# Eight delta-rule heads: from eight turns to nine overlapped ones, with a smaller set of tile products, and conditional row loads for the experts

**Trace summary.** How to read it: one execution, slowest core, us unless ns; L and a number is a source line. 1 busy time by engine, 2 the same in 40 slices (tenths; PEclk the granted TensorE clock), 3 DMA queues, 4 the chain that set the end, 5 groups by cost and what they waited for, 6 DMA issues and landing times. The chain is left out here.

```text
span 7408.5 us, 54996 instructions
## 1 busy us (share of the span) xinstructions
PE 5757.4 (78%) x20581; PEld 3242.3 (44%) x20581; DVE 2624.5 (35%) x5578; ACT 1202.3 (16%) x2352; POOL 593.5 (8%) x607
## 2 busy tenths in 40 slices
PE   6957586787667866989867777777788967899998
PEld 2433232333333322535336656556644545554443
DVE  0053111103521111000026666666624876444333
ACT  0042000102300010000013333333300123100000
POOL 0000000000000000000001111111100011112111
PEclk9968698897778878999977777777779988999999
DMA  5112387121126825221310000000034356997775
GB/s 176 68 38 71 136 327 280 66 102 41 63 86 274 322 97 199 82 99 57 102 28 13 20 20 20 20 20 18 14 119 105 90 152 192 261 254 264 280 282 195
DMA packets 448603, 936.14 MB, mean 126 GB/s; under 512 B 58194, under 2 KB 231250, under 8 KB 426066
## 3 DMA queue, kind: packets, MB, share of 16 engines
q1 hardware_dynamic: 368450, 718.70, 29.1%
q0 software_dynamic: 41472, 151.01, 6.1%
q10 hardware_dynamic: 38416, 62.92, 2.3%
HBM read 881.13 MB, written 152.06 MB: 139 GB/s over the span
## 5 line engine op out<-in xcount | busy, mean ns | idle before, releaser
L293 PE MATMUL PS<-HT,W 128*128 128x512 f32 x1792 | 797.2, 605 | 95.6 <-PEq L109 95.6
L2668 PE MATMUL PS<-HT,UT 128*128 128x384 f32 x2048 | 684.5, 495 | 14.6 <-DVE UT L2800 14.6
L2700 PE MATMUL PS<-W,room 128*128 128x512 f32 x1536 | 661.1, 593 | 3.3 <-DVE room L2881 3.3
L293 PEld LDWEIGHTS PS<-HT,W 128*128 128x128 f32 x1792 | 347.7, 195 | 526.4 <-issue 524.8
L315 DVE COPY stage<-PS 128x512 f32<-128x512 f32 (+1 forms) x102 | 63.6, 623 | 1391.7 <-PE PS L293 954.5
L2668 PEld LDWEIGHTS PS<-HT,UT 128*128 128x128 f32 x2048 | 396.7, 195 | 288.3 <-issue 19.0
L1120 PE MATMUL PS<-W,XT 128*64 128x512 f32 x1536 | 395.3, 674 | 124.4 <-issue 124.4
L2700 PEld LDWEIGHTS PS<-W,room 128*128 128x128 f32 x1536 | 292.4, 190 | 371.8 <-issue 371.8
L290 PE MATMUL PS<-W,HT 128*128 128x512 f32 x896 | 396.5, 605 | 34.7 <-PEq L109 34.7
L230 PE MATMUL PS<-ident,xn 128*128 128x128 f32 x240 | 52.4, 389 | 322.5 <-DVE xn L215 322.5
L326 ACT ACTIVATE stage<-PS 128x512 f32<-128x512 f32 x102 | 70.9, 695 | 1395.5 <-PE PS L293 952.2
(11 more groups left out here) (495 smaller groups left out, 8894.5 us busy)
## 6 DMA issues: line engine op xcount, KB each, us to landing
W<-in_w_exp_gate SPq DMA_DIRECT2D x96, 1024.0 KB
W<-in_w_exp_up SPq DMA_DIRECT2D x96, 1024.0 KB
WD<-in_w_exp_down SPq DMA_DIRECT2D x96, 1024.0 KB
W<-in_w_in SPq DMA_DIRECT2D x42, 2048.0 KB
W<-in_expert_u SPq DMA_DIRECT2D x512, 128.0 KB, 8.6
W<-in_expert_v SPq DMA_DIRECT2D x32, 2048.0 KB, 8.9
XB<-XS ACTq DMA_DIRECT2D x48, 512.0 KB, 7.4
YS<-YB ACTq DMA_DIRECT2D x48, 512.0 KB, 7.1
```

The lines of the kernel that those rows point to most:

```text
L293: t = pe.matmul(ps, c.W[n][:, d, m * P:(m + 1) * P], h[:, d, 0:width], start=(d == 0), stop=(d == ND - 1))
L2668: t = pe.matmul(c.PS[e % 2][:, 0:self.DENSE], self.UT[e % self.AHEAD][:, d, :], c.HT[:, d, P:S], start=(d == 0), stop=(d == ND - 1))
L2700: t = pe.matmul(c.PS[2 * tt + col][:], self.GE[n % 3][:, q, (tt - 1) * P:tt * P], self.V[n % 2][:, q, col * BANK:(col + 1) * BANK], start= ...
```

**Starting point.**

| what | before |
|---|---|
| median of three runs (lowest to highest) | 7397.65 us (7394.42 to 7403.03) |
| the profiled execution's own time, and its span | 7410.2 us, 7408.5 us |
| TensorE matmul busy in the span | 5757.4 us (78%), 20,581 instructions |
| VectorE busy | 2624.5 us (35%) |
| ScalarE busy | 1202.3 us (16%) |
| GpSimd busy | 593.5 us (8%) |
| from about 3,878 to 5,426 us: VectorE busy, granted TensorE clock | 980.5 us of 1,548, 0.74 |

**Computes.**

```python
def _gdn_chunked(q, k, v, g, beta, s0):        # one direction, chunks of 64
    gc = jnp.cumsum(g, axis=-1)
    decay = where(incl, exp(where(incl, gc_i - gc_j, 0)), 0)
    m = where(strict, einsum('bhnid,bhnjd->bhnij', k * beta, k) * decay, 0)
    a = m + eye
    sol = triangular_solve(a, [v * beta, k * beta * exp(gc)], lower, unit_diagonal)
    u, w = sol
    qk = einsum('bhnid,bhnjd->bhnij', q, k) * decay
    q_dec, k_dec, tot = q * exp(gc), k * exp(gc[-1] - gc), exp(gc[-1])
    def step(S, xs):                           # 12 chunks, one after the other
        v_new = u_c - w_c @ S
        o_c = qd_c @ S + qk_c @ v_new
        S = tot_c * S + kd_c^T @ v_new
    ...
# q and k of a head: silu(conv of 3 taps), then divided by their l2 norm
# o = rmsnorm(o_forward + o_backward) * silu(gate)

# first block, per layer: 32 experts, top 2 of 512 tokens, blocks of rows
xs = concatenate([t, zeros])[slot_tok].reshape(n_blk, MOE_BLOCK, D)
ys = map(lambda xb, e: (silu(xb @ w_gate[e]) * (xb @ w_up[e])) @ w_down[e], (xs, blk_e))
```

**Patch.**

- The heads run in nine turns. Turn h holds the tiles and the linear head of head h, the state chain and norm of head h - 1 (`late_...`), and the preparation of head h + 1, all interleaved from the start. What two heads need at once has two buffers; some of these lie in the tile of X, which is stored to DRAM before the heads and loaded again after them.
- There are two slots for tiles in place of three.
- A tile keeps one of the two triangles by products; VectorE transposes it (in blocks of 32 x 32) to get the other. The four products that spread the gates become one of 512 columns, the four that multiply the keys become one of 256. With these, 43 products of a tile become 29.
- The chain's products share one PSUM bank, and the two directions share their semaphores.
- In the expert blocks, the rows of a block over the first 32 are loaded under a condition that ScalarE's queue reads from SBUF, from the fourth block of the program on.

The core of the diff:

```diff
+    def held(self, n):
+
+        o = self.blocks[n] - N_EXPERTS
+        if o < 0:
+            return {}
+        return dict(cond=self.c.a.value_load(self.R.some[0:1, ds(o, 1)], min_val=0, max_val=1))
+
     def load_rows(self, n):
-        self.c.a.dma_start(self.XB[n % 3][:], self.XS[ds(self.blocks[n] * ROWS, P), :]).then_inc(*self.c.xb_in[n % 3].up())
+        kw = self.held(n) if n > 2 else {}
+        self.c.a.dma_start(self.XB[n % 3][:], self.XS[ds(self.blocks[n] * ROWS, P), :],
+                           **kw).then_inc(*self.c.xb_in[n % 3].up())
...
-SLOTS = 3
+SLOTS = 2
...
-    VECTOR = "gates spread md cut triangle sub1 sub2 sub3 sub4 sub5"
+    VECTOR = "gates spread md cut triangle turn0 sub1 turn1 sub2 turn2 sub3 turn3 sub4 turn4 sub5"
...
+        self.KROWS = [[c.W[0][:, i, :] for i in range(NA)], [spare[:, i * BANK:(i + 1) * BANK] for i in range(NA)]]
+        self.WU = [[x.rearrange("p (a f) -> p a f", a=4) for x in rows] for rows in self.KROWS]
...
-                v.tensor_scalar(GBC[:, d, :], c.ones[:], c.g_log[:, i, col[d]], None, ALU.mult)
-                t = v.tensor_scalar(GBC[:, 2 + d, :], c.ones[:], c.beta[:, i, col[d]], None, ALU.mult)
+                v.tensor_scalar(GBC[:, d, :], c.CS[:, d, :], c.g_log[:, i, col[d]], None, ALU.mult)
+                t = v.tensor_scalar(GBC[:, 2 + d, :], c.ident[:], c.beta[:, i, col[d]], None, ALU.mult)
...
                 gcol = c.gsum[:, i, col[d]]
-                v.tensor_scalar(DD[:, d, :], gcb[:, d, :], gcol, 0.0, ALU.subtract, ALU.max)
                 v.tensor_scalar(DD[:, 2 + d, :], gcb[:, d, :], gcol, 0.0, ALU.subtract, ALU.min)
...
-            v.tensor_tensor(MD, self.four(ps[:]), DD, ALU.mult).then_inc(*ve.up("md"))
+            v.tensor_tensor(MD[:, 2:4, :], bb, DD[:, 2:4, :], ALU.mult).then_inc(*ve.up("md"))
...
-            v.tensor_tensor(TU, MD, self.LM0, ALU.mult).then_inc(*ve.up("cut"))
+            A, B = TU[:, 0:2, :], TU[:, 2:4, :]
+            flat = lambda x: x.rearrange("p a f -> p (a f)")
+            v.tensor_tensor(B, MD[:, 2:4, :], c.LM[:, 0, :, :], ALU.mult).then_inc(*ve.up("cut"))
             yield
             v.wait_ge(*ve.at("cut", r))
-            v.tensor_tensor(TU, c.ident[:].unsqueeze(1).to_broadcast([P, 4, P]), TU,
-                            ALU.subtract).then_inc(*ve.up("triangle"))
+            v.tensor_tensor(B, c.ident[:].unsqueeze(1).to_broadcast([P, 2, P]), B, ALU.subtract).then_inc(*ve.up("triangle"))
             for lv in range(1, LEVELS):
                 yield
+                v.wait_ge(*ve.at(f"sub{lv - 1}" if lv > 1 else "triangle", r))
+                src, dst = (A, B) if lv > 1 else (B, A)
+                v.transpose(flat(dst), flat(src)).then_inc(*ve.up(f"turn{lv - 1}"))
                 yield
                 yield
                 yield
                 v.wait_ge(*te.at(f"t{lv}", r))
-                o = 0 if lv < LEVELS - 1 else 2
-                v.tensor_tensor(TU[:, o:4, :], TU[:, o:4, :], self.four(ps[:, o * P:4 * P]),
-                                ALU.subtract).then_inc(*ve.up(f"sub{lv}"))
+                v.wait_ge(*ve.at(f"turn{lv - 1}", r))
+                x = A if lv < LEVELS - 1 else B
+                v.tensor_tensor(x, x, bb, ALU.subtract).then_inc(*ve.up(f"sub{lv}"))
...
-            a.activation(DD[:, 0:2, :], DD[:, 0:2, :], ACT.Exp, scale=-1.0)
...
-            for d in range(2):
-                pe.matmul(ps[:, d * P:(d + 1) * P], GBC[:, d, :], c.CS[:, d, :], start=True, stop=True)
-                t = pe.matmul(ps[:, (2 + d) * P:(3 + d) * P], GBC[:, 2 + d, :], c.ident[:], start=True, stop=True)
-            t.then_inc(*te.up("sums"))
+            pe.matmul(ps[:], c.ones[:], GBC.rearrange("p a f -> p (a f)"), start=True, stop=True).then_inc(*te.up("sums"))
             yield
             yield
             pe.wait_ge(*ve.at("spread", r))
             pe.wait_ge(*sc.at("eg", r))
-            for d in range(2):
-                pe.matmul(ps[:, d * P:(d + 1) * P], KT2[:, d, :], kt, start=True, stop=True)
-                t = pe.matmul(ps[:, (2 + d) * P:(3 + d) * P], kt, KT2[:, d, :], start=True, stop=True)
-            t.then_inc(*te.up("products"))
+            pe.matmul(ps[:, 2 * P:4 * P], kt, KT2.rearrange("p a f -> p (a f)"), start=True,
+                      stop=True).then_inc(*te.up("products"))
...
                 pe.wait_ge(*po.at(f"nl{lv}", r))
-                pe.wait_ge(*ve.at(f"sub{lv - 1}" if lv > 1 else "triangle", r))
+                pe.wait_ge(*ve.at(f"sub{lv - 1}" if lv > 1 else "turn0", r))
                 for d in range(2):
                     t = pe.matmul(ps[:, d * P:(d + 1) * P], NL[(lv - 1) % 2][:, d, :], TU[:, d, :], start=True, stop=True)
                 t.then_inc(*te.up(f"y{lv}"))
                 yield
                 yield
                 pe.wait_ge(*sc.at(f"y{lv}", r))
+                pe.wait_ge(*ve.at(f"turn{lv - 1}", r))
                 for d in range(2):
-                    if lv < LEVELS - 1:
-                        pe.matmul(ps[:, d * P:(d + 1) * P], TU[:, 2 + d, :], YS[:, d, :], start=True, stop=True)
-                    t = pe.matmul(ps[:, (2 + d) * P:(3 + d) * P], YS[:, d, :], TU[:, 2 + d, :], start=True, stop=True)
+                    ab = (TU[:, 2 + d, :], YS[:, d, :])
+                    ab = ab if lv < LEVELS - 1 else ab[::-1]
+                    t = pe.matmul(ps[:, (2 + d) * P:(3 + d) * P], *ab, start=True, stop=True)
                 t.then_inc(*te.up(f"t{lv}"))
...
+    def tiles_of(self, tile):
         yield from in_turns([self.tiles(tile, slot) for slot in range(SLOTS)])
...
+    def late_vector(self, h):
+        c, v, s, p = self.c, self.c.v, self.s, h % 2
+        WU, TS = self.WU[p], self.TS[p]
         for d in range(2):
             t = v.memset(self.ST[d][0][:], 0.0)
         t.then_inc(s.zeroed, 1)
         for k in range(NCH):
+            v.wait_ge(s.probed, k + 1)
             for d in range(2):
                 i, half = ORDER[d][k]
                 lo, hi = half * CHUNK, (half + 1) * CHUNK
+                if k > OUT_FROM + 1:
+                    v.wait_ge(s.mixed[d], k - OUT_FROM - 1)
+                t = v.tensor_tensor(self.VN[d][k % 2][lo:hi, :], WU[i][lo:hi, 2 + d, :],
+                                    c.PS[2][lo:hi, d * P:(d + 1) * P], ALU.subtract)
+            t.then_inc(s.fresh, 1)
+            yield
+            v.wait_ge(s.updated, 2 * k + 2)
+            for d in range(2):
+                i, half = ORDER[d][k]
                 if k > OUT_FROM:
                     v.wait_ge(s.mixed[d], k - OUT_FROM)
+                t = v.scalar_tensor_tensor(out=self.ST[d][1 - k % 2][:], in0=self.ST[d][k % 2][:],
+                                           scalar=TS[:, i, d, half:half + 1], in1=c.PS[2][:, (2 + d) * P:(3 + d) * P],
+                                           op0=ALU.mult, op1=ALU.add)
+            t.then_inc(s.carried, 1)
+            yield
+        ot, ya, sq, *tmp = self.KROWS[p]
...
+    def late_pe(self, h):
+        c, pe, s, p = self.c, self.c.pe, self.s, h % 2
+        WU, KD, QD, QK = self.WU[p], self.KD[p], self.QD[p], self.QK[p]
         pe.wait_ge(s.zeroed, 1)
         first = True
         for k in range(NCH):
+            if k:
+                pe.wait_ge(s.carried, k)
             for d in range(2):
                 i, half = ORDER[d][k]
                 lo, hi = half * CHUNK, (half + 1) * CHUNK
+                t = pe.matmul(c.PS[2][lo:hi, d * P:(d + 1) * P], WU[i][:, d, lo:hi], self.ST[d][k % 2][:], start=True,
+                              stop=True, skip_group_check=True)
+            t.then_inc(s.probed, 1)
+            yield
+            pe.wait_ge(s.fresh, k + 1)
             for d in range(2):
                 i, half = ORDER[d][k]
                 lo, hi = half * CHUNK, (half + 1) * CHUNK
+                if d:
+                    pe.wait_ge(s.updated, 2 * k + 1)
+                pe.matmul(c.PS[2][:, (2 + d) * P:(3 + d) * P], KD[i][lo:hi, d, :], self.VN[d][k % 2][lo:hi, :],
+                          start=True, stop=True, skip_group_check=True).then_inc(s.updated, 1)
+            if k >= OUT_FROM:
+                for d in range(2):
+                    i, half = ORDER[d][k]
+                    lo, hi = half * CHUNK, (half + 1) * CHUNK
                     o = self.OT[:, i * P + lo:i * P + hi]
+                    pe.matmul(o, self.ST[d][k % 2][:], QD[i][:, d, lo:hi], start=first, stop=False, skip_group_check=True)
                     first = False
                     if d:
                         pe.wait_ge(s.mixed[0], k - OUT_FROM + 1)
                     elif k > OUT_FROM:
                         pe.wait_ge(s.mixed[1], k - OUT_FROM)
+                    pe.matmul(o, self.VN[d][k % 2][lo:hi, :], QK[i][lo:hi, d, lo:hi], start=False, stop=True,
                               skip_group_check=True).then_inc(s.mixed[d], 1)
             yield
+        yield from column_norm_pe(c, self.norm, c.PS[2], self.KROWS[p][2], S)
...
```

(201 more changed lines are left out.)

109 lines of the change are left out of this document (23 added, 86 removed).

**Predicted.** VectorE's work, about 118 us per head, was taken as the floor of a turn. The heads' turns, 7 x 165 + 200 = 1,355 us, were 205 us less than now, giving 7,190 us, 8 times in 10 between 7,030 and 7,330 us.

**Effect.** The kernel needs nearly the same time, 0.17% more.

The changed kernel takes 7,407.61 us (median of 12 runs, 7,396.7 to 7,413.73), the kernel before 7,393.9 us (12 runs). The ratio is 1.0017, 95% interval 1.0009 to 1.0025: the change made the kernel slower by 14 us (0.17%), where 205 us of gain were forecast.

The account below looks back on a forecast made before the run.

Parts of the forecast that it names:

- the floor of a turn: Delta/linear heads: VectorE still needs about 118 us per head, and no turn can be shorter than that.
- the second round: Second round of tiles in a turn: carries the linear chain and takes about 42 us.
- TensorE's lost products: Tiles of the heads: TensorE loses about 14 products per tile, though the joined ones move more columns.
- The nine turns: Delta/linear heads: 7 x 165 + 200 = 1,355 us in all, 205 us less than now.
- the first turn: First turn of the heads: 135 us, against 165 us for a full turn.
- The last turn: Last turn of the heads: holds only a chain and a norm, 65 us.
- the third round: Third round of a turn: only tiles, waiting on latencies, about 30 us.
- The first round: First round of a turn: chain, most linear VectorE work and norms, some 80 us of VectorE work taking 90 to 105.
- The 628 ns: VectorE in the heads: cost given for a full-width subtraction or cut; half-width ones were to save on it.
- VectorE's transposition of 256 columns: Tiles of the heads: five turns per tile on VectorE, each estimated at some 350 ns.
- The side terms: Storing and reloading X costs about 10 us; row loads left out in expert blocks give back about as much.
- The losing case that was named: Heads: chain steps wait behind tile and norm work, full turn 195 us, total 7,450 us; slower by over 0.2%: 0.09.

**Why the prediction was wrong.**

**The main cause.** The forecast was 7,190 us, and the kernel came out at 7,407.61, a little above the 7,393.9 us of before. The heads took as long as before (1,547 us by their turns, 1,548 us by the stretch before). The largest part of what was missing, some 17 us in a turn by estimate, is a round in which TensorE ran at half clock. In the second of a turn's three rounds of tiles the granted clock fell while TensorE waited some 4 us for VectorE, and then stayed low for about 46 us although TensorE hardly paused: it was 0.57 over the round's 71 us, and 0.50 over 40 us in the middle, with TensorE busy 39.56 us of them. Before, it came back some 10 us after such a wait, and the corresponding round ran at 0.92. With the tile products that the change had removed put back, unread, the clock in the middle was 0.98 and the kernel took 7,323.67 us, 84 us less for more work. With 12 unread products of 512 columns per head in that round it took 7,349.56 us (clock 0.99); with the same number of 64 columns it took 7,457.68 us (clock 0.50). Why the clock came back in some of these mixes of products and not in others stays open.

**The step that failed.** The prediction took VectorE's busy time as the floor of a turn, and priced the second round, that of the linear head's chain, at 42 us. It gives no working for it; two thirds of the 62 us of before, for two tiles in place of three, would be 41, and those 62 us had run at a clock of 0.92. The round took 71 us, with VectorE busy 33 us of them. The prediction had counted TensorE's lost products as a saving and never asked at which clock the rest would run: in the middle of the round, one level of the tiles took 8.98 us at half clock, and 5.91 us at the upper level with four products more.

**What that step was worth.** The nine turns were forecast at 135 + 7 x 165 + 65 = 1,355 us and took 165 + 7 x 188 + 66 = 1,547, 192 us more: 30 us in the first turn, which was not taken apart, 23 us in each of the seven full ones, 1 us in the last. In a full turn the second round is 29 us over its price. How much of the 29 us the clock alone takes is not measured exactly, since no run had the high clock without extra work. Three estimates agree. By the levels, 8.98 us against 5.91 less four products of 0.22 us each (0.88), it is about 4 us in each of some four to five steady levels, 16 to 20 us per turn. With the products put back the round took 57 us, 16 products of 0.22 us of them extra, which leaves 53.5; with the products of 512 columns it took 66 us, 12 products of about 1 us of them extra, which leaves 54; against 71 that is some 17 us. The other 12 us are missing from the price even where the clock comes back, and they lie in the start of the round: until the first product of a level it takes 24.7 us, and took 19.3 us before; it did not shrink with the number of tiles, where two thirds would have been 13.

**What was right, and what was luck.** The overlap works: with it alone undone the kernel took 7,626.77 us, so it earns 219 us. It did not shorten the heads, because the rest of a turn grew: without the chain beside it, three rounds of two tiles took 155 us, against 124 us for two rounds of three tiles before, which held a little less; half clock in the second of the three (0.61 there) is part of the 31 us. What two slots in place of three cost by themselves was not tried. The last turn took 66 us against 65 forecast, the third round 32 against 30, and VectorE was busy 115 us in a full turn against 118. The first round was priced at 90 to 105 us, for some 80 us of VectorE work "at the utilisation seen now"; it took 85 us, but with 61 us of that work, so that this price came near by luck. At the utilisation of the first round before (46.87 us of 62) 80 us of work would take 106, and the 90 does not come out. The 628 ns that the prediction gives a full-width subtraction are a mean over two widths; the full width took 681 ns. VectorE's transposition of 256 columns cost 419 ns in place of 350, five per tile and so 2 us per head. Both change little.

The side terms (storing and reloading X against the row loads left out) cancelled about as forecast. The last projection product before the heads begins 12 us earlier (3,768.9 us, before 3,780.8), the tiles' first instruction only 3.5 us earlier (3,881.2, before 3,884.7), which by difference leaves about 8 us for storing X; after the heads TensorE waits 35.5 us in place of 30.1, some 5 us for the reload. That the 12 us come from the row loads left out is not shown: 2.5 us of them are there before the first row load is issued (875.9 us, before 878.4), and TensorE's waits for the rows are the same (103.2 us, before 104.0).

**The losing case that was named** was another one: chain steps that wait behind tile and norm work, a full turn of 195 us, and 7,450 us in all. The total came near it, but by another way: the interleaved order was no net loss, since with the chain run ahead of the tiles the kernel took 219 us more. What sets the first round (85 us) stays open. With a product of 512 columns more per chain step, beside the products put back, its granted clock rose from 0.71 to 0.84 and it stayed at 87 us; VectorE (63 us of 87) and the waits between engines are the candidates, and a gain from the clock that the added work used up is not excluded.

On reading such a profile, the Trainium skill (Trainium Kernel Development and Optimization, Performance Expectations) says that matmul busy time is a bad metric for the distance from the peak, because matmuls are pipelined. The trace agrees that it misleads, though here by the clock: busy 39.56 us of 40 at half clock and 24.56 us of 25 at full clock look alike, and the levels take 8.98 and 5.91 us. The Trainium skill (TensorE: Matmul & The Clock Gate, What's actually happening) has the clock at one of two levels, 1.2 or 2.4 GHz; the rows agree, with 0.50 in the middle of the round, and 0.98 to 0.99 there with products added.

**What to carry to other kernels.**

Before you count removed matmuls as a gain, look at the granted clock of the stretch that they leave behind: where TensorE is the bound, a stretch that drops from the upper level to the lower one costs up to twice as much (here eight instructions took 2.02 us in place of 1.11), and that can be more than what was removed. When a forecast scales a round of the old kernel, scale it at both levels and let the worse one be a rival with a price; and scale only the part that grows with what you change, since the start of a round may stay as it is. A handful of unread products in that stretch is a cheap test on the chip: if its granted clock rises and the kernel gets faster, the clock had a part in it. If the clock stays, as with products of 64 columns here, the test says nothing.

**What was not expected of the hardware.**

TensorE stood at 0.50 for 50 us with no gap in its busy time (50.00 of 50.00 us, in the run with 12 more products of 64 columns), and at 0.99 for 35 us with the same products at 512 columns (35.00 of 35.00 us). A busy row of the page does not tell the clock. What the chip measures to choose the level was not tried and stays open.

A transposition of 128 x 256 float32 on VectorE took 419 ns, against 1,241 ns for 128 x 1,024 in the same kernel: by these two, a quarter of the columns costs a third of the time.
